# Padding behind every row instead of behind every block of a weight stream in DRAM

## The chip, the cores and the metric

The kernel runs on 8 cores of one Trainium2 chip. Each core has its own engines, its own on-chip memory (128 partitions), 16 DMA engines that bring data from DRAM, and its own copy of all inputs in DRAM. Nothing is exchanged between the cores. The metric is the device time of the slowest core in microseconds; less is better. Before the change the median of three runs is 805.33 us (804.88 to 808.05).

## The reference

One layer of a decoder for 512 tokens of width 2048, all in float32. Each of three parts is normalised first and added to the residual stream:

```
n = rms_norm(h, g_mix);  z = n @ w_in          # q | k | v | conv B | C | h | two gates
y_attn = sliding_window_sink_attention(q, k, v, sinks) @ w_attn_o    # 16 heads, window 128
y_conv = gated_short_conv(ch, cb, cc, conv_w) @ w_conv_o             # causal, width 3
h = h + (sigmoid(ga) * y_attn + sigmoid(gc) * y_conv) @ w_out
h = h + memory_cross_attention(rms_norm(h, g_xattn), rms_norm(mem, g_mem), w_xq, w_xkv, w_xo)
gu = rms_norm(h, g_ffn) @ w_gate_up            # D_FF = 5632
h = h + (silu(gate half) * up half) @ w_down
out = rms_norm(h, g_final)
```

The weights are some 260 MB, and every one of them is needed for every token.

## The kernel before

The 512 tokens are split over the cores, 64 to each, plus the 128 tokens before them as a halo for the attention window. So each core reads all weights once and multiplies 64 rows by them.

The host lays the weights out in the order in which they are used, as slots of 128 rows by 2048 numbers (`weight_slots`, line 1156). Two slots that follow each other are put side by side: row p of a block holds row p of the first slot and then row p of the second, 16384 bytes in all. The 128 rows of a block lie end to end in DRAM, 2097152 bytes, and behind each block stand PAD = 20864 unused numbers, 83456 bytes. `stored(n)` (line 124) is the view of the block that begins with slot n: 128 rows of 16384 bytes.

On the chip a ring of 16 slots receives them (`ring`, RING = 16, two slots to a load, PER = 2). SyncE issues all the loads from one loop: where a load would overwrite slots still in use, it first waits at line 338 until both have been given back, and then issues one DMA of 2 MB at line 346 from `stored(n)` into both slots of all 128 partitions. The last block is loaded in four pieces, the first slot by line 341 and the second in three parts by line 343. Three semaphores' families govern this: a load signals that it has landed, the engine that used a slot last gives it back, and TensorE waits for the landing ahead of a slot's first matmul. The same queue carries the core's own tokens (`h`), the halo (`x_halo`, line 349) and the memory tokens (`mem_rows`); ScalarE's queue carries the constants (rows of 417 numbers, 1668 bytes), the parameters and half of the output.

TensorE walks through the slots in order: q, k and v, convolution (lines 410, 443, 448, 462, 468), the two gates (line 385), the memory's keys and values in split precision (line 578, with VectorE and ScalarE making the parts from the ring), the projections of both branches and the output (lines 385, 397), cross-attention, and then the wide feed-forward part (lines 410 and 385), which fills the time from about 425 us on.

The lines that the change touches, all quoted from the kernel before:

```
PAD = 2 * 10432
weights_d = given("weights", [SLOTS // PER, P * PER * SLOT + PAD])
return weights_d[n // PER:n // PER + 1, 0:P * PER * SLOT].rearrange("a (p w) -> (a p) w", p=P)
return np.pad(twos, ((0, 0), (0, PAD)))
```

Of the kernel before, what the change touches and what calls it, by code (L numbers as in the profile page):

```python
# [33 lines left out]
P = 128  # L34
# [31 lines left out]
SLOT = 2048  # L66
RING = 16
PER = 2

PAD = 2 * 10432  # L70
S_Q = 0
S_KV = S_Q + D * NQ * HD // (P * SLOT)
S_CONV = S_KV + D * 2 * NKV * HD // (P * SLOT)
# [11 lines left out]
SLOTS = S_DOWN + FT  # L85
# [5 lines left out]
def group_width(i):  # L91
    return min(GROUP, FF - GROUP * i)
# [16 lines left out]
def build_program():  # L109
    nc = bass.Bass("TRN2", target_bir_lowering=False)  # L110

    def given(name, shape):
        return nc.dram_tensor(name, shape, F32, kind="ExternalInput").ap()
# [4 lines left out]
    consts_d = given("consts", [P, CONSTS])  # L118
    params_d = given("params", [P, 4 * KT + QH + TAPS * CT])
    g_final_d = given("g_final_halves", [2, D // 2 + P])  # L120
    weights_d = given("weights", [SLOTS // PER, P * PER * SLOT + PAD])

    def stored(n):
        return weights_d[n // PER:n // PER + 1, 0:P * PER * SLOT].rearrange("a (p w) -> (a p) w", p=P)
    out_d = nc.dram_tensor("out_folded", [P, D // 2], F32, kind="ExternalOutput").ap()

    with ExitStack() as ctx:
# [204 lines left out]
        @block.sync  # L332
        def _(sp):
            sp.dma_start(h[:, :], x_own_d).then_inc(s_x, 16)
            for n in range(0, SLOTS, PER):
                if n >= RING:
                    for i in range(PER):
                        sp.wait_ge(*used(n + i - RING))
                if n == SLOTS - PER:
                    before, last = stored(n)[:, 0:SLOT], stored(n)[:, SLOT:2 * SLOT]  # L340
                    sp.dma_start(slot(n), before).then_inc(s_loaded[n % RING // PER], 16)
                    for (lo, hi), signal in zip(LAST_PIECES, s_last):
                        sp.dma_start(*(w.rearrange("p (h w) -> p h w", h=2)[:, :, lo:hi] for w in (slot(n + 1), last))
                                     ).then_inc(signal, 16)
                    continue
                sp.dma_start(ring[:, n % RING:n % RING + PER, :].rearrange("p a w -> p (a w)"), stored(n)  # L346
                             ).then_inc(s_loaded[n % RING // PER], 16)
                if n == 0:
                    sp.dma_start(x_halo[:, :], x_halo_d).then_inc(s_halo, 16)
                if n == RING:  # L350

                    sp.wait_ge(s_haloT, 4)
                    for mt in range(MT):
                        sp.dma_start(mem_rows[mt][:, :], mem_d[mt]).then_inc(s_mem[mt], 16)
            sp.wait_ge(s_y, 1)
            sp.dma_start(out_d[:, 0:BANK], y[:, 0:BANK]).then_inc(s_out[0], 16)
            sp.wait_ge(s_out[0], 16)
# [766 lines left out]
def folded_rows(w):  # L1124

    rows, cols = w.shape
    return w.reshape(2, rows // (2 * P), P, cols).transpose(1, 0, 2, 3).reshape(rows // P, P, cols)


def slots_of(tiles):  # L1130

    k, _, cols = tiles.shape
    per = SLOT // cols
    return tiles.reshape(k // per, per, P, cols).transpose(0, 2, 1, 3).reshape(k // per, P, SLOT)


def weight_slots(w_in, w_attn_o, w_conv_o, w_out, w_xq, w_xkv, w_xo, w_gate_up, w_down):

    kv, c0 = NQ * HD, NQ * HD + 2 * NKV * HD
    tiles = folded_rows(w_in)  # L1140
    parts = [slots_of(tiles[:, :, 0:kv]), slots_of(tiles[:, :, kv:c0])]
    cb, cc, ch = (slots_of(tiles[:, :, c0 + CONV * i:c0 + CONV * i + CONV]) for i in range(3))
    parts += [np.stack([cc, ch], axis=1).reshape(-1, P, SLOT), cb]
    ga = c0 + 3 * CONV
    parts += [tiles[:, :, ga:ga + D], tiles[:, :, ga + D:ga + 2 * D], slots_of(folded_rows(w_xkv)), folded_rows(w_conv_o)]

    parts.append(w_attn_o.reshape(2, 2, 2, 2, HD, D).transpose(0, 3, 2, 1, 4, 5).reshape(CT, P, D))
    parts += [folded_rows(w_out), slots_of(folded_rows(w_xq)), w_xo.reshape(XH, XHD, D)]
    gu = folded_rows(w_gate_up)
    for i in range(GROUPS):  # L1150
        for c in (GROUP * i, FF + GROUP * i):
            parts.append(slots_of(gu[:, :, c:c + group_width(i)]))
    for i in range(GROUPS):
        parts.append(folded_rows(w_down[GROUP * i:GROUP * i + group_width(i)]))
    slots = np.concatenate(parts, axis=0)
    twos = slots.reshape(SLOTS // PER, PER, P, SLOT).transpose(0, 2, 1, 3).reshape(SLOTS // PER, P * PER * SLOT)
    return np.pad(twos, ((0, 0), (0, PAD)))


def fold(rows):  # L1160
# [65 lines left out]
```

## Time and profile before

| what | value |
|---|---|
| median of three runs | 805.33 us (804.88 to 808.05) |
| the profiled execution's own time | 806.65 us |
| its span (first to last instruction, slowest core, core 1) | 805.1 us |
| TensorE busy | 628.7 us, 78% of the span |
| VectorE, ScalarE busy | 88.6 us (11%), 70.0 us (9%) |
| DMA, mean rate over the span | 329 GB/s, 263.99 MB read |
| chain that ended last | DMA into the ring 65%, TensorE 32% |

The profile is of one execution on the chip. The span goes from the first to the last instruction of the slowest core; the execution's own time holds in addition what lies around it. "Busy" is the time in which an engine works on an instruction. The chain that ended last is followed back from the last instruction, at each step to what released it. The time of a load in it counts from its issue to its landing, and so includes its wait behind earlier loads in the queue.

### The profile page before, as it was taken

Reading aid. Unit: us, or ns where it says so; the run is one execution under the profiler, and the core shown is the slowest. Engines: PE = TensorE matmul, PEld = TensorE weight load, DVE = VectorE, ACT = ScalarE, POOL = GpSimd, SP = SyncE. Lnnn points to the kernel's source line nnn. Section 1 sums busy time; section 2 is a strip of 40 time slices with the busy share of each in tenths; the row PEclk is TensorE's granted clock in tenths of the full one; section 3 lists DMA queues with packets and bytes.
Section 4 is the critical chain, followed back from the end, with each engine's and each line's share of the span. In section 5 each row is a group of like instructions: output and inputs, shape, how many; then the busy total and the mean of one; then the engine's idle time right before and its main releaser. Section 6 shows DMA issues by size and latency. Waiting matters only on the chain.

```text
span 805.1 us, 6788 instructions; the slowest of 8 cores (800.7 to 805.1 us)
## 1 busy us (share of the span) xinstructions
PE 628.7 (78%) x2662; PEld 257.9 (32%) x2662; DVE 88.6 (11%) x195; ACT 70.0 (9%) x134; POOL 0.2 (0%) x4
## 2 busy tenths in 40 slices
PE   3799888767879999997897766867666678687777
PEld 1343233223228853533432222212222243222223
DVE  1203000302006640102100000000000001000001
ACT  2003010202013310103110000000000000000000
POOL 0000000000000000000000000000000000000000
PEclk9999998998777888889797898899999989878787
DMA  9999999999999999999999999999999999999991
GB/s 273 328 334 331 330 331 339 334 339 342 336 340 337 341 335 341 337 336 341 337 340 340 339 337 339 339 339 338 341 339 337 341 339 339 339 341 341 341 324 67
DMA packets 19858, 264.95 MB, mean 329 GB/s; under 512 B 2290, under 2 KB 2930, under 8 KB 3572
## 3 DMA queue, kind: packets, MB, share of 16 engines
q1 hardware_dynamic: 19392, 263.99, 97.0%
q10 hardware_dynamic: 436, 0.53, 0.2%
q8 instruction: 22, 0.36, 0.2%
q14 instruction: 8, 0.07, 0.0%
HBM read 263.99 MB, written 0.52 MB: 329 GB/s over the span
## 4 chain that ended last, share of the span: by engine, by line
DMA 65%; PE 32%; issue 1%; ACT 1%; DVE 1%; SPq 0%; DVEq 0%; ACTq 0%
DMA ring<-weights 65%; PE bank L385 11%; PE bank L578 6%; PE bank L410 5%; PE bank L397 2%; PE bank L448 2%; PE bank L462 2%; PE bank L443 1%; PE bank L468 1%; PE bank L561 1%; PE bank L655 0%; PE bank L544 0%; PE bank L717 0%; SPq L346 0%; ACT L860 0%
## 5 line engine op out<-in xcount | busy, mean ns | idle before, releaser
L410 PE MATMUL bank<-ring,x_t 128*64 128x512 f32 (+1 forms) x960 | 229.0, 628 | 95.5 <-DMA ring<-weights 88.6
L410 PEld LDWEIGHTS bank<-ring,x_t 128*64 128x64 f32 x960 | 84.7, 154 | 231.3 <-issue 227.1
L385 PE MATMUL bank<-ring,hid_t 128*64 128x512 f32 x344 | 97.7, 720 | 29.1 <-DMA ring<-weights 28.8
L385 PE MATMUL bank<-ring,x_t 128*64 128x512 f32 x256 | 70.8, 704 | 24.4 <-DMA ring<-weights 24.3
L385 PEld LDWEIGHTS bank<-ring,hid_t 128*64 128x64 f32 x344 | 31.4, 159 | 94.4 <-issue 94.3
L385 PEld LDWEIGHTS bank<-ring,x_t 128*64 128x64 f32 x256 | 23.1, 157 | 70.3 <-issue 70.2
L462 PE MATMUL bank<-ring,x_t 128*64 128x512 f32 x128 | 29.2, 598 | 3.3 <-DMA ring<-weights 3.2
L578 PE MATMUL bank<-w_hi,mem_hi 128*128 128x512 f32 x64 | 29.8, 465 | 1.7 <-DVE w_lo L1037 1.7
L385 PE MATMUL bank<-ring,merged_t 128*64 128x512 f32 x112 | 28.2, 668 | 0.4 <-ACT merged_t L736 0.4
L578 PE MATMUL bank<-w_hi,mem_lo 128*128 128x512 f32 x64 | 28.3, 442 | 0.0
L578 PE MATMUL bank<-w_lo,mem_hi 128*128 128x512 f32 x64 | 28.1, 439 | 0.0
L880 ACT ACTIVATE silu<-bank,stats 128x512 f32<-128x512 f32 (+1 forms) x6 | 3.9, 652 | 230.7 <-PE bank L410 230.7
L736 ACT ACTIVATE w_hi<-ring 128x512 fp32r<-128x512 f32 x32 | 19.9, 632 | 31.9 <-PE bank L578 31.9
L1037 DVE TENSOR_TENSOR w_lo<-ring,w_hi 128x512 fp32r<-128x512 f32 x32 | 20.5, 682 | 0.0
L1098 DVE SCALAR_TENSOR_TENSOR hid<-bank,stats,silu 128x512 f32<-128x512 f32 (+1 forms) x6 | 4.2, 706 | 139.0 <-PE bank L410 139.0
L1089 DVE COPY hid_t<-bank 128x512 f32<-128x512 f32 (+1 forms) x6 | 3.9, 647 | 122.3 <-PE bank L670 122.3
L385 PE MATMUL bank<-ring,conv_t 128*64 128x512 f32 x64 | 17.0, 700 | 0.0
L462 PEld LDWEIGHTS bank<-ring,x_t 128*64 128x64 f32 x128 | 9.3, 136 | 23.1 <-issue 23.1
L578 PEld LDWEIGHTS bank<-w_hi,mem_hi 128*128 128x128 f32 x64 | 14.2, 222 | 5.1 <-issue 2.9
L468 PE MATMUL bank<-ring,halo_t 128*32 128x512 f32 x128 | 15.4, 598 | 0.0
L578 PEld LDWEIGHTS bank<-w_lo,mem_hi 128*128 128x128 f32 x64 | 14.3, 224 | 3.0
L578 PEld LDWEIGHTS bank<-w_hi,mem_lo 128*128 128x128 f32 x64 | 14.2, 223 | 2.1
(186 smaller groups left out, 279.7 us busy)
## 6 DMA issues: line engine op xcount, KB each, us to landing
ring<-weights SPq DMA_DIRECT2D x123, 2048.0 KB, 44.9
mem_rows<-mem_rows SPq DMA_DIRECT2D x2, 1024.0 KB, 43.5
x_halo<-x_halo SPq DMA_DIRECT2D x1, 1024.0 KB, 15.5
ring<-weights SPq DMA_DIRECT2D x1, 1024.0 KB, 39.0
h<-x_own SPq DMA_DIRECT2D x1, 512.0 KB, 5.9
ring<-weights SPq DMA_DIRECT2D x1, 512.0 KB, 39.9
ring<-weights SPq DMA_DIRECT2D x2, 256.0 KB, 37.4
out_folded<-y SPq DMA_DIRECT2D x1, 256.0 KB, 2.2
```

Of the source, the lines that this page charges most:

```text
L385: mm = nc.tensor.matmul(banks[c][half * T:half * T + T, :], left, slot(n)[:, col:col + BANK], start=first, stop=last)
L397: mm = nc.tensor.matmul(banks[c][half * T:half * T + T, :], left(k), slot(n + k)[:, col:col + BANK], start=k == first, stop=k == last)
L410: mm = nc.tensor.matmul(bk[half * T:half * T + T, 0:width], left(k), slot(n)[:, col:col + width], start=k == 0, stop=k == KT - 1)
L443: nc.tensor.matmul(bank[1][part * T:part * T + T, 0:NKV * HD], row(k), slot(n)[:, BANK * i + 256 * part:BANK * i + 256 * part + 256], star ...
L448: mm = nc.tensor.matmul(bank[6][:, :], halo_t[:, k, :], slot(n)[:, BANK * i:BANK * i + BANK], start=k == 0, stop=k == KT - 1)
L462: nc.tensor.matmul(bk[half * T:half * T + T, :], row(k), slot(m)[:, col:col + BANK], start=k == 0, stop=k == KT - 1)
L468: mm = nc.tensor.matmul(bank[3][32 * part:32 * part + 32, :], halo_t[:, k, HALO - 32:HALO], slot(m)[:, col:col + BANK], start=k == 0, stop ...
L561: mm = nc.tensor.transpose(bank[(0, 6)[k % 2]][:, mt * P:mt * P + P], mem_rows[mt][:, c * P:c * P + P], ident)
L578: mm = nc.tensor.matmul(xkv_bank[c][mt][:, :], rows, w[:, j % SPLITS, :], start=k == 0 and i == 0, stop=k == KT - 1 and i == 2)
L736: return nc.scalar.activation(out, src, ACT.Copy, scale=scale)
L1037: low = nc.vector.tensor_tensor(w_lo[:, j % SPLITS, :], slot(S_MEM + k // 2)[:, col:col + XW], w_hi[:, j % SPLITS, :], ALU.subtract)
L1098: nc.vector.scalar_tensor_tensor(hid[:, i % 2, 0:w], bank[(7, 6)[i % 2]][:, 0:w], rms[5], silu[:, i % 2, 0:w], ALU.mult, ALU.mult).then_in ...
```

## The change

Each row of a block, which holds a row of two slots, gets 272 unused numbers (1088 bytes) behind it. Rows of a block are then 17472 bytes apart instead of 16384, and blocks 2236416 bytes instead of 2180608. The padding behind the block goes. The tensor in DRAM gets a dimension of its own for the rows; the view that the loads use still has 128 rows of 16384 bytes. Nothing else is changed: no instruction, wait, slot or order.

```
-PAD = 2 * 10432
+PAD = 272
...
-    weights_d = given("weights", [SLOTS // PER, P * PER * SLOT + PAD])
+    weights_d = given("weights", [SLOTS // PER, P, PER * SLOT + PAD])
 
     def stored(n):
-        return weights_d[n // PER:n // PER + 1, 0:P * PER * SLOT].rearrange("a (p w) -> (a p) w", p=P)
+        return weights_d[n // PER, :, 0:PER * SLOT]
...
-    twos = slots.reshape(SLOTS // PER, PER, P, SLOT).transpose(0, 2, 1, 3).reshape(SLOTS // PER, P * PER * SLOT)
-    return np.pad(twos, ((0, 0), (0, PAD)))
+    twos = slots.reshape(SLOTS // PER, PER, P, SLOT).transpose(0, 2, 1, 3).reshape(SLOTS // PER, P, PER * SLOT)
+    return np.pad(twos, ((0, 0), (0, 0), (0, PAD)))
```

## Rows read from the trace of the kernel before

**Rows 1.** Each core: span, mean granted TensorE clock.

```profile
core 0: 804.4 us, clock 0.872
core 1: 805.1 us, clock 0.870
core 2: 801.0 us, clock 0.856
core 3: 801.0 us, clock 0.872
...
core 6: 800.7 us, clock 0.812
core 7: 802.1 us, clock 0.818
```

**Rows 2.** The page's DMA packets and queues: packets, MB, share of 16 engines.

```profile
DMA packets 19858, 264.95 MB, mean 329 GB/s; under 512 B 2290, under 2 KB 2930, under 8 KB 3572
...
q1 hardware_dynamic: 19392, 263.99, 97.0%
...
q8 instruction: 22, 0.36, 0.2%
q14 instruction: 8, 0.07, 0.0%
```

**Rows 3.** SyncE's waits; issues (count, KB each, us to landing); issue time, ns.

```profile
SPq L338 <- PE bank L410: 306.2, 106, 11.6
SPq L338 <- PE bank L385: 232.7, 87, 9.9
...
ring<-weights SPq DMA_DIRECT2D x123, 2048.0 KB, 44.9
...
h<-x_own SPq DMA_DIRECT2D x1, 512.0 KB, 5.9
...
consts_s<-consts ACTq DMA_DIRECT2D x1, 208.5 KB, 6.1
...
L346 SPq DMA_DIRECT2D ring<-weights x123: 327/328/1537, 1.5 to 745.3; - x123
```

**Rows 4.** TensorE's waits (us, times, longest): whole span; last row 240 to 400.

```profile
PE bank L410 <- DMA ring<-weights: 88.6, 42, 3.6
PE bank L385 <- DMA ring<-weights: 53.1, 29, 3.4
...
PE bank L649 <- DVE xp L1074: 4.7, 1, 4.7
```

**Rows 5.** DMA issues between 300 and 320 us.

```profile
ring<-weights SPq DMA_DIRECT2D x5, 2048.0 KB, 22.7
```

**Rows 6.** Core 1 by stretches: length, busy by engine, clock, DMA share, GB/s.

```profile
20.00:120.00 100.00, 88.19 (x455) 32.04 (x457) 14.15 (x55) 10.05 (x22) 0.00 (x0) 0.98 1.00 331
120.00:240.00 120.00, 92.23 (x384) 33.61 (x380) 12.25 (x19) 12.82 (x32) 0.00 (x0) 0.84 1.00 338
240.00:400.00 160.00, 149.38 (x644) 83.23 (x643) 46.40 (x88) 32.85 (x61) 0.00 (x0) 0.82 1.00 338
400.00:780.00 380.00, 274.88 (x1102) 99.13 (x1100) 10.63 (x21) 8.16 (x11) 0.00 (x0) 0.88 1.00 339
...
20.00:40.00 20.00, 14.79 (x68) 6.17 (x70) 5.65 (x18) 0.41 (x2) 0.00 (x0) 0.94 0.99 326
480.00:500.00 20.00, 13.98 (x48) 4.60 (x48) 0.75 (x1) 0.00 (x0) 0.00 (x0) 0.83 0.99 344
```

**Rows 7.** Core 6 by the same stretches, first and last.

```profile
20.00:120.00 100.00, 94.69 (x410) 31.54 (x410) 13.50 (x54) 8.04 (x19) 0.00 (x0) 0.82 1.00 333
...
400.00:780.00 380.00, 297.51 (x1118) 102.95 (x1118) 12.35 (x23) 8.89 (x13) 0.00 (x0) 0.80 1.00 339
```

**Rows 8.** GB/s of core 1 in 40 slices of 1 us, 0 to 40 us.

```profile
GB/s 0 0 125 333 456 194 277 235 268 285 369 243 234 298 295 401 360 344 328 410 328 279 311 360 295 360 393 279 360 360 328 311 246 426 246 311 344 360 328 295
```

**Rows 9.** The last landing on the chain: start, us, what.

```profile
739.24 45.14 DMA ring<-weights
```

## The prediction

> **What bounds the kernel now.** I read the times of the cores first, then the queues, then who waits for whom, then the rates by stage, then the chain. Core 6 ends first at 800.7 us and core 1 last at 805.1 [rows 1], so no single core is the story. Neighbours end close together: 0 and 1 at 804.4 and 805.1 us, 2 and 3 both at 801.0, 6 and 7 at 800.7 and 802.1. That fits a limit which two neighbours share, though no row shows such a thing directly.
>
> One queue moves nearly everything: 263.99 MB, and its packets fill 97% of the time of 16 DMA engines [rows 2]. The packet sizes say how a row travels. Of 19858 packets 3572 are under 8 KB, so 16286 are not. The 123 loads of 2048 KB with 128 rows each make 15744; the 8 KB rows (128 of the halo, 256 of the memory, 128 of the last block's first slot) and the 22 + 8 packets of the two instruction queues make 542 more, and the sum is 16286. So each row of 16384 B already goes as one packet, although the rows of a block lie end to end in DRAM.
>
> SyncE waits for 306.2 and 232.7 us at line 338 for two of TensorE's lines to give slots back, but a load takes 44.9 us from issue to landing [rows 3]. At 339 GB/s one load of 2.097 MB needs 6.2 us, so about seven are queued ahead of a new one. SyncE's waits are therefore off the path while that backlog lasts. TensorE in turn waits 88.6 and 53.1 us for weights, 142 us together; within the stretch 240 to 400 us its longest wait of all is 4.7 us, for VectorE [rows 4]. There the queue's backlog thins: loads issued from 300 to 320 us land after 22.7 us [rows 5]. This is the only stretch in which TensorE sets the pace, and DMA still runs at 338 GB/s through it [rows 6].
>
> By stage core 1 reads 331, 338, 338 and 339 GB/s at a DMA share of 1.00 [rows 6]; core 6 goes from 333 to 339 [rows 7]. The engines themselves can do more: single microseconds of the first 40 show 401, 410 and 426 GB/s [rows 8]. So the bound is what the memory side hands to 16 engines that always have work. The last landing on the chain takes 45.14 us from 739.24, to 784.38 us [rows 9], and then come some 21 us of work to the end of the span, on the last slots and the output, which the rate of the loads hardly touches.
>
> **The change, part by part.** *Instructions.* Line 124 gives a view with 128 rows before and after; the number of loads, their order, their waits and their semaphores stay. SyncE's 327 ns for an issue [rows 3] is off the path and doesn't grow by anything I can see: 0. The backlog covers it: even 1 us more for each load would be less than the 6.2 us that a load takes.
>
> *Packets.* A row stays 16384 B in one piece on both sides, so the count stays 19392 and the bytes 263.99 MB. Padding is never read. Cost 0.
>
> *Where blocks start.* Before, blocks are 2097152 + 83456 = 2180608 B apart; after, 128 x 17472 = 2236416 B. The new distance is a multiple of 8192, the old one of 512. With loads landing out of step by microseconds this is the smallest of the terms; I take 0 and leave it inside the bounds below.
>
> *Where rows start.* This is the change proper. Before, rows of a block start 16384 B apart, so all 16 engines that start together stand at the same place modulo 16384. After, they start 17472 B apart, 1088 B further on per row, spread over all of that span. If engines that stand at like addresses hinder one another, the trace should show it worst while they are still in step. It shows a trace of that: 331 GB/s in 20 to 120 us against 339 after 400 us on core 1, 333 against 339 on core 6 [rows 6, 7]. Were the whole difference cured, core 1 would save 100 x (1 - 331/339) = 2.4 us, then 120 x (1 - 338/339) = 0.4 and 160 x (1 - 338/339) = 0.5: 3.2 us. Part of that early stretch has other loads in it (halo, memory rows in 8 KB rows), so from 0 to -3.2 us; I take -1.5. Once the engines have drifted apart they already stand at unlike addresses, which is why I expect no more after that. The bound on the far side is the best rate that the trace shows over 20 us, 344 GB/s [rows 6]: the four stages move 33.1 + 40.6 + 54.1 + 128.8 = 256.6 MB in 760 us, and at 344 GB/s this would take 745.8 us, -14.2 us.
>
> *Alignment.* 17472 = 273 x 64. Every row used to start on a multiple of 512 B; now only a multiple of 64 is kept by all. If the read side works in whole pieces of g bytes, a row that starts off a piece touches one piece more. For g = 256 three rows in four do, 65 pieces for 64: 0.75/64 = 1.17% of about 780 us of reading, +9.1 us. For g = 128 it is 0.5/128 = 0.39%, +3.0 us; for g = 512, 0.875/32 = 2.7%, +21 us; for g = 64 nothing. No row here prices it. The nearest, 1668 B rows of the constants, land in 6.1 us beside a 512 KB load in 5.9 us [rows 3], both from a queue that was just filling, and show no large penalty. I take +1.5 us, near the zero end, as the rates say that time goes to waiting on memory and not to handling pieces inside an engine.
>
> The Trainium skill (DMA: Bandwidth & Descriptors, How a descriptor splits into AXI transactions) speaks against the change: a transaction has to start at a multiple of 256 B, and bytes fetched ahead of a descriptor's start are thrown away but still take beats. By that rule the mean waste is (0 + 64 + 128 + 192)/4 = 96 B of 16384, 0.59%, an estimate of +4.6 us if those beats are what binds. The 426 GB/s of single microseconds [rows 8] says that an engine's beats are not the bound at 339, so the rule may hold and cost nothing.
>
> *Sum.* -1.5 + 1.5 = 0 on the profiled execution's 806.65 us (span 805.1 and 1.55 around it). That execution is 1.3 us over the median of 805.33, so the forecast against the median is 805.3 us.
>
> **Rivals.**
> *Rows spread out read faster throughout.* Mechanism: engines at like offsets fall behind one another all the time, not only at first; unlike starts lift the rate to what the best windows show. For it: 20 us windows go from 326 to 344 GB/s [rows 6], which a fixed limit would not do. Against: the engines drift anyway and the rate after 400 us stands at 339 on cores 1 and 6 alike. Time: 805.3 - 14.2 = 791 us at the full 344, 798 at half. TensorE would not eat this: by 400 us the lead is 7 us, less than the 22.7 us of backlog left in the tightest place [rows 5]. The Trainium skill (DMA: Bandwidth & Descriptors, Latency and other measured facts) says that row pitches of megabytes at powers of two slow DMA, that 4 KiB of padding cured it where 192 B did not, and names contiguous tiles as the other cure; the tiles here are contiguous before the change, so by that rule this rival gains nothing, and no row here shows such a pitch.
>
> *Rows off their boundary cost one piece more.* Place: the read of each of the 15744 rows; price +9.1 us for pieces of 256 B; it decides from the point where the memory side counts pieces rather than bytes used. For it: reading is the bound, so any surplus goes to the end undiminished. Against: the rows of the constants. Time 814 us; with the waste alone (0.59%) 810 us; 826 for pieces of 512 B.
>
> *The change doesn't do what it says.* If the new view were cut into shorter pieces, the packet count would rise from 19392. Rows are one packet now with no gap between them, so a gap gives no reason to cut. If rows went as two pieces of 8 KB, nothing here prices it; I give it a few per cent inside the slower case.
>
> **How the numbers follow.** A measurement of this kernel can tell about 0.5%, 4 us. Forecast, no change that can be told (801.3 to 809.3 us): 0.41. Faster throughout, about 791 to 801 us: 0.30. Slower by pieces, about 810 to 826 us: 0.29, the uncertain packet shape included. The likeliest one's own range is 802 to 809 us. The range for 8 in 10 reaches to the 344 GB/s end and to the 256 B price with a little for the spread of medians: 791 to 816 us.
>
> **What would show it.** The mean GB/s of the stages 400 to 780 us decides: 338 to 340 means no effect, 342 or more the first rival, 335 or less the second. Gain at the start only would show as over 335 GB/s in 20 to 120 us with the later rate unchanged. The queue must keep 19392 packets and 263.99 MB; more packets means that the view was cut. TensorE's waits for weights should move by what the span moves, and the work after the last landing should stay near 21 us. I am wrong if the rate moves by over 1% either way, above all if it moves evenly from the first stage to the last.

## The result and the profile after

The changed kernel takes 811.49 us (median of six runs, 809.91 to 814.21) against 805.3 us of the kernel before in the same job: a ratio of 1.0074, 95% interval 1.0058 to 1.0089. It is slower by 6.2 us. The profiled execution took 810.43 us, 3.8 us more than that of before.

What the queue moves is the same to the packet. The page's packet line and the queue with the weights (packets, MB, share of 16 engines), after:

```profile
DMA packets 19858, 264.95 MB, mean 328 GB/s; under 512 B 2290, under 2 KB 2930, under 8 KB 3572
...
q1 hardware_dynamic: 19392, 263.99, 97.5%
```

Count, bytes and sizes are those of [rows 2]. The view was not cut into shorter pieces. The packets fill 97.5% of a longer span where they filled 97.0%, so the same packets take longer.

SyncE's issues (ns: least, median, most) and its longest wait, then TensorE's two longest waits for weights, after:

```profile
L346 SPq DMA_DIRECT2D ring<-weights x123: 327/328/2320, 1.5 to 751.0; - x123
...
SPq L338 <- PE bank L410: 304.0, 106, 11.4
```

```profile
PE bank L410 <- DMA ring<-weights: 74.3, 45, 3.1
PE bank L385 <- DMA ring<-weights: 49.5, 31, 3.7
```

The issue still takes 328 ns and the wait is that of [rows 3]. TensorE waits less for weights than in [rows 4], 124 us for 142: this is a different core (4 for 1), with its own course of the clock, so these waits don't show the loss. The rates by stage do. Core 4 of after (the slowest), then core 6, stretches with length, busy time by engine, granted clock, DMA share, GB/s:

```profile
20.00:120.00 100.00, 89.29 (x454) 32.89 (x454) 14.16 (x55) 10.05 (x22) 0.00 (x0) 0.97 1.00 327
120.00:240.00 120.00, 97.03 (x368) 33.17 (x365) 12.24 (x19) 11.28 (x28) 0.00 (x0) 0.77 1.00 334
240.00:400.00 160.00, 140.36 (x632) 81.07 (x630) 44.01 (x84) 32.93 (x59) 0.00 (x0) 0.86 0.99 333
400.00:780.00 380.00, 295.76 (x1124) 102.94 (x1122) 13.04 (x24) 9.61 (x15) 0.00 (x0) 0.80 1.00 337
```

```profile
20.00:120.00 100.00, 89.27 (x458) 32.37 (x454) 14.14 (x55) 10.27 (x24) 0.00 (x0) 0.98 1.00 332
...
400.00:780.00 380.00, 296.05 (x1118) 102.14 (x1114) 12.90 (x24) 9.61 (x15) 0.00 (x0) 0.81 1.00 338
```

Core 1 of before had 331, 338, 338 and 339 [rows 6], core 6 went from 333 to 339 [rows 7]. As a mean over all eight cores of each profile the four stages fall from 332.6, 336.0, 338.3 and 339.3 GB/s to 330.5, 334.3, 335.3 and 337.9, that is by 0.6, 0.5, 0.9 and 0.4%. Weighted with their lengths (100, 120, 160 and 380 us) these are 0.6 + 0.6 + 1.4 + 1.5 = 4.1 us, and the profiled executions differ by 3.8. So the loss lies in the read rate, from the first stage to the last, and in no stall of its own.

The chain's end on core 4 of after (start, us, what):

```profile
750.95 44.03 DMA ring<-weights
...
795.12 5.37 PE bank L385 x24
```

This landing on the chain ends at 794.98 us, and 13.9 us follow, for 20.7 us behind [rows 9]. The two chains leave the stream at different loads: core 1 of before had more matmuls left behind its landing. The sum over stages above is the better account.

### The profile page after: what moved, and what is told of

It is laid out like the page before. It is cut to its first block, busy times and chain, and to the rows that moved or that the text cites. A ratio compares the mean times of both kernels' runs of the same rounds, so it can differ in the third digit from the quotient of the medians.

```text
span 808.9 us, 6788 instructions; the slowest of 8 cores (803.8 to 808.9 us)
## 1 busy us (share of the span) xinstructions
PE 645.6 (80%) x2662; PEld 259.4 (32%) x2662; DVE 88.6 (11%) x195; ACT 69.9 (9%) x134; POOL 0.2 (0%) x4
## 3 DMA queue, kind: packets, MB, share of 16 engines
q1 hardware_dynamic: 19392, 263.99, 97.5%
## 4 chain that ended last, share of the span: by engine, by line
DMA 70%; PE 27%; DVE 1%; issue 1%; ACT 1%; SPq 0%; DVEq 0%; ACTq 0%
DMA ring<-weights 70%; PE bank L385 7%; PE bank L578 6%; PE bank L410 5%; PE bank L448 2%; PE bank L462 2%; PE bank L397 2%; PE bank L443 1%; PE bank L468 1%; PE bank L561 1%; PE bank L655 0%; SPq L346 0%; PE bank L544 0%; PE bank L717 0%; ACT L860 0%
## 5 line engine op out<-in xcount | busy, mean ns | idle before, releaser
L410 PE MATMUL bank<-ring,x_t 128*64 128x512 f32 (+1 forms) x960 | 241.4, 657 | 81.8 <-DMA ring<-weights 74.3
L410 PEld LDWEIGHTS bank<-ring,x_t 128*64 128x64 f32 x960 | 86.3, 158 | 228.0 <-issue 222.1
L385 PE MATMUL bank<-ring,hid_t 128*64 128x512 f32 x344 | 99.5, 732 | 28.4 <-DMA ring<-weights 28.4
L385 PE MATMUL bank<-ring,x_t 128*64 128x512 f32 x256 | 76.9, 756 | 17.5 <-DMA ring<-weights 17.4
L385 PEld LDWEIGHTS bank<-ring,x_t 128*64 128x64 f32 x256 | 23.7, 166 | 68.9 <-issue 68.9
L462 PE MATMUL bank<-ring,x_t 128*64 128x512 f32 x128 | 29.2, 598 | 3.6 <-DMA ring<-weights 3.6
L462 PEld LDWEIGHTS bank<-ring,x_t 128*64 128x64 f32 x128 | 9.3, 136 | 23.4 <-issue 23.4
L385 PEld LDWEIGHTS bank<-ring,merged_t 128*64 128x64 f32 x112 | 9.3, 149 | 21.0 <-issue 21.0
L448 PE MATMUL bank<-ring,halo_t 128*128 128x512 f32 x32 | 15.3, 619 | 0.0
```

The lines of the kernel that those rows point to most:

```text
L385: mm = nc.tensor.matmul(banks[c][half * T:half * T + T, :], left, slot(n)[:, col:col + BANK], start=first, stop=last)
L410: mm = nc.tensor.matmul(bk[half * T:half * T + T, 0:width], left(k), slot(n)[:, col:col + width], start=k == 0, stop=k == KT - 1)
L448: mm = nc.tensor.matmul(bank[6][:, :], halo_t[:, k, :], slot(n)[:, BANK * i:BANK * i + BANK], start=k == 0, stop=k == KT - 1)
L462: nc.tensor.matmul(bk[half * T:half * T + T, :], row(k), slot(m)[:, col:col + BANK], start=k == 0, stop=k == KT - 1)
```

## The experiments

They were measured in four groups, here called jobs. Each ratio is to the kernel before on the same chip in the same job. The kernel before itself took 791.6 to 797.3 us in these four jobs and 805.3 when the change was first measured, so ratios are compared and not times.

| rows start | rows apart | blocks apart | ratio to before | 95% interval |
|---|---|---|---|---|
| before: multiples of 512 | 16384 | 2180608 | 1 | |
| the change: 0, 64, 128, 192 in turn | 17472 | 2236416 | 1.0074, 1.0053, 1.0049 | 1.0058-1.0089, 1.0035-1.0070, 1.0034-1.0064 |
| multiples of 1024 | 17408 | 2228224 | 1.0004 | 0.9988-1.0021 |
| 0, 128 in turn | 17536 | 2244608 | 1.0000 | 0.9987-1.0013 |
| 0, 64, 128, 192 in turn | 17728 | 2269184 | 1.0018 | 1.0006-1.0030 |
| all at 64, end to end | 16384 | 2180608 | 1.0159 | 1.0133-1.0186 |
| all at 128, end to end | 16384 | 2180608 | 1.0118 | 1.0097-1.0138 |
| all at 192, end to end | 16384 | 2180608 | 1.0157 | 1.0134-1.0179 |
| all at 256, end to end | 16384 | 2180608 | 0.9992 | 0.9980-1.0005 |
| all at 64, gaps | 17408 | 2228224 | 1.0050 | 1.0032-1.0067 |
| all at 128, gaps | 17408 | 2228224 | 1.0041 | 1.0028-1.0054 |
| multiples of 8192, end to end | 16384 | 2097152 | 1.0070 | 1.0042-1.0097 |
| multiples of 8192, end to end | 16384 | 2236416 | 1.0023 | 1.0008-1.0039 |
| multiples of 8192, end to end | 16384 | 2244608 | 0.9998 | 0.9986-1.0010 |
| the change's rows | 17472 | 2244608 | 1.0027 | 1.0014-1.0041 |
| multiples of 1024 | 17408 | 2236416 | 0.9986 | 0.9974-0.9997 |

"Start" is the place of a row's first byte past a multiple of 256 bytes, except where a larger multiple is named. It is counted from the start of the tensor, whose own address no view shows; that a move by 64, 128 or 192 bytes costs and one by 256 doesn't fits an address on a multiple of 256. Of the seventeen 95% intervals here about one can miss by chance, so an effect of 0.2% that rests on a single row is weak.

**First job: which of three things costs.** The change with another padding:

```
-PAD = 272
+PAD = 256
```

> The change with 1024 unused bytes behind every row in place of 1088: rows 17408 bytes apart, every one on a multiple of 1024, still with a gap behind each and still spread modulo 16384. Theory A (rows that start off a multiple of 256 bytes cost): 804 to 807 us, the kernel before. Theory B (gaps between rows, or the spread of the engines' addresses, cost): 810 to 813 us, as after the change. Theory C (the distance of the blocks costs; here 2228224 bytes, a multiple of 131072): 810 us or more.

Measured 1.0004. Rows with gaps between them, spread modulo 16384, lose nothing while they start on a boundary. Theory B (gaps or spread cost) falls, and theory C shows no price for this distance. The hope of the opposite sign, that the spread helps, is not borne out either.

The kernel before, moved by 64 bytes:

```
+SHIFT = 16
...
-        return weights_d[n // PER:n // PER + 1, 0:P * PER * SLOT].rearrange(...)
+        return weights_d[n // PER:n // PER + 1, SHIFT:SHIFT + P * PER * SLOT].rearrange(...)
...
-    return np.pad(twos, ((0, 0), (0, PAD)))
+    return np.pad(twos, ((0, 0), (SHIFT, PAD - SHIFT)))
```

> The kernel before with every block moved 64 bytes on: no gaps between rows, blocks 2180608 bytes apart as before, but each row starts 64 bytes behind a multiple of 512. Theory A, paid by bytes fetched ahead of the start: 64 of 16384 is 0.39%, +3 us, 808 us. Theory A, paid by pieces of 256 bytes: 65 for 64 in every row, 1.56% of 780 us, +12 us, 817 us. Theories B and C: 805 us.

Measured 1.0159, close to the price of one piece of 256 bytes in 64 for every row (1.56%) and four times the bytes ahead of the start (0.39%). The start of a row matters, by itself and with nothing else changed.

No padding, and the padding of the new block distance, both with rows end to end:

```
-PAD = 2 * 10432
+PAD = 0
```

> No padding at all: rows end to end, blocks end to end, 2097152 bytes apart. Theory C (the old distance of the blocks was worth something): over 809 us. Theories A and B: 804 to 807 us.

```
-PAD = 2 * 10432
+PAD = 34816
```

> The kernel before with 139264 bytes behind each block, which puts the blocks 2236416 bytes apart as the change does, rows end to end and on multiples of 8192. Theory C (that distance costs): 810 to 813 us. Theories A and B: 804 to 807 us.

Measured 1.0070 and 1.0023. Both intervals exclude 1: with rows end to end the distance between blocks matters too, by 0.7% where blocks lie end to end and by 0.2% at the change's distance. Theory C holds for the first; for the second it wanted 0.6% or more. Spans and mean granted clocks of the profiled execution without padding show how its cores part:

```profile
core 0: 789.3 us, clock 0.898
core 1: 789.0 us, clock 0.906
core 2: 796.4 us, clock 0.861
core 3: 796.2 us, clock 0.860
```

Cores 0 and 1 end early together and 2 and 3 late together, much as neighbours do in [rows 1]. But each is one execution. In another execution without padding core 0 ended at 790.8 us and core 1 at 797.2, so neighbours need not keep company. What recurs is the spread: in the six executions without padding the last core ended 7.3 to 11.3 us behind the first, for 2.7 to 8.3 us in the kernel before, and the mean over all cores rose by 0.43% where the slowest core's time rose by 0.70%. In the profiled execution the rate hardly shows the loss: from 400 to 700 us the cores read 344.0 GB/s on average, and 344.1 with rows 17408 bytes apart in the same job. Core 2, the slowest in both, without padding and with those rows (columns as above):

```profile
400.00:700.00 300.00, 229.98 (x918) 82.37 (x918) 11.01 (x21) 8.16 (x11) 0.00 (x0) 0.85 1.00 344
```

```profile
400.00:700.00 300.00, 230.93 (x928) 83.01 (x929) 10.97 (x21) 8.16 (x11) 0.00 (x0) 0.85 1.00 344
```

What makes the loss without padding stays open.

**Second job: which boundary.** The same move by 128, 192 and 256 bytes (SHIFT = 32, 48, 64), and the change with PAD = 288, 1152 bytes behind each row:

> The kernel before with every block moved 128 bytes on, rows end to end; the move by 64 bytes took 1.59% more. Theory A1 (each row off a multiple of 256 bytes costs one piece of 256 more, wherever in the piece it starts): ratio 1.016. Theory A2 (only rows off a multiple of 128 bytes cost): 1.000. Theory A3 (bytes fetched ahead of the start, at the price that 64 bytes had): 1.03.

> The kernel before with every block moved 192 bytes on. Theory A1: ratio 1.016. Theory A2: 1.016, as 192 is off a multiple of 128. Theory A3: 1.048.

> The kernel before with every block moved 256 bytes on. Theories A1 to A3: ratio 1.000. If the boundary that matters is 512 bytes, or if it is the move as such that costs: 1.016.

> The change with 1152 unused bytes behind every row in place of 1088: rows 17536 bytes apart, all on multiples of 128, every second one off a multiple of 256, none of them 64 bytes off. Theory A1: half the rows pay one piece of 64, 0.78%, ratio 1.008. Theory A2: 1.000. Were a row pitch near 17.5 KB bad for another reason than its boundaries: about 1.007, as the change had.

Measured 1.0118, 1.0157, 0.9992 and 1.0000. The boundary is 256 bytes: at 256 everything is back. Neither the bytes ahead of the start (A3 wanted 1.03 and 1.048) nor 128 (A2 wanted 1.000 for a move by 128) explains the first two; A1 comes nearest, and 128 is cheaper than it says. The last kernel, however, contradicts A1: with half the rows at 128 and gaps between them nothing was lost. A pitch near 17.5 KB is then not bad in itself.

The stretches 400 to 700 us (columns as above) of the kernels moved by 64, 128 and 256 bytes, each on its slowest core:

```profile
400.00:700.00 300.00, 225.59 (x898) 80.64 (x896) 10.37 (x20) 8.16 (x11) 0.00 (x0) 0.84 0.98 341
```

```profile
400.00:700.00 300.00, 230.32 (x910) 82.48 (x910) 10.95 (x21) 8.16 (x11) 0.00 (x0) 0.83 0.98 340
```

```profile
400.00:700.00 300.00, 216.99 (x904) 80.30 (x900) 9.89 (x17) 6.68 (x9) 0.00 (x0) 0.90 1.00 344
```

What to see is the DMA share: 0.98 at 64 and 128 bytes, 1.00 at 256. The first of the three ran on another chip than the other two; there the kernel with rows 17408 bytes apart has 1.00 and 344 GB/s as well. A row occupies an engine for share x 16 x 16384 B / rate, about 753 ns at 64 bytes and 762 ns at 256. The packets are not longer; the engines stand idle for 2% of the time between them. The changed kernel has a share of 0.99 to 1.00 in every stage and lower rates than the kernel before, so it loses in another way: its packets are longer.

**Third job: gaps and boundaries together.** Rows 17408 bytes apart (which cost nothing), moved on by 64 and by 128 bytes:

```
-PAD = 272
+PAD = 256
+SHIFT = 16        # 32 in the second kernel
...
-        return weights_d[n // PER, :, 0:PER * SLOT]
+        return weights_d[n // PER, :, SHIFT:SHIFT + PER * SLOT]
...
-    return np.pad(twos, ((0, 0), (0, 0), (0, PAD)))
+    return np.pad(twos, ((0, 0), (0, 0), (SHIFT, PAD - SHIFT)))
```

> Rows 17408 bytes apart (1024 unused behind each, a ratio of 1.000 by itself), and every row 64 bytes on from a multiple of 1024. Theory G (a row that starts on an odd multiple of 64 costs some 1.5%, one on a multiple of 128 nothing as long as a gap lies between rows): 1.015. Theory H (it is the start of a whole load that has to be on a multiple of 256, the single rows don't matter): also 1.016, as the load starts there too. If gaps between the rows make all boundaries harmless and the change lost by its pitch: 1.000.

> The same with every row 128 bytes on. Theory G: 1.000. Theory H: 1.012, as the move by 128 bytes had with rows end to end. Theory F (each row's own start matters, gap or not, at 128 bytes as well): 1.012, but then the rows 17536 bytes apart should have had 1.006 and had 1.000.

Measured 1.0050 and 1.0041. Every theory missed a size here: with gaps a start off the boundary costs a third of what it costs with rows end to end, and 64 and 128 bytes cost alike. Stretch 400 to 700 us at 64 bytes with gaps, and the queue's line of this kernel and of the one at 64 bytes end to end:

```profile
400.00:700.00 300.00, 242.44 (x928) 85.38 (x926) 12.49 (x24) 9.61 (x15) 0.00 (x0) 0.79 1.00 340
```

```profile
q1 hardware_dynamic: 19392, 263.99, 97.4%
```

```profile
q1 hardware_dynamic: 19392, 263.99, 95.1%
```

With gaps the share is 1.00 (97.4% over the span for 95.1%) and the idle time is gone. So the loss has two forms. With gaps, where every row is off a boundary, the reading itself takes 0.4 to 0.5% longer; where such rows lie end to end, engines idle between packets. The change shows the first form.

Another pitch with the same starts, PAD = 336, and the change on this chip:

> The change with 1344 unused bytes behind every row in place of 1088: rows 17728 bytes apart, 277 times 64, so that half of the rows again start on odd multiples of 64. Theory G: 1.007, as the change. Theory H: 1.000, as each load still starts on a multiple of 128 x 64 = 8192. If the change lost by its own pitch of 17472 for some other reason: 1.000.

> The change itself, beside the three others on one chip. Theory G: 1.007 to 1.008. Theory H: the loads' starts are on multiples of 8192, so 1.000, against the 1.0074 measured before; something else would then have to explain that.

Measured 1.0018 and 1.0053. Theory G (1.007) is too high for the first, and theory H (1.000) falls with the second, whose loads all start on multiples of 8192. Both have the starts 0, 64, 128 and 192 in turn, so three rows in four off the boundary. By the two runs above that would be (0.50 + 0.41 + 0.50)/4 = 0.35%, an estimate that takes 192 to cost what 64 does (not tried with gaps) and the price to grow with the number of such rows. One lies below that and the other above. The same estimate gives rows 17536 bytes apart 0.41/2 = 0.2%, and they measured 1.0000 with an interval to 1.0013. So the starts decide whether there is a loss to pay, but a sum over rows doesn't give its size to better than some 0.2%.

**Fourth job: the distance of the blocks.** The change's rows with 8192 bytes more behind each block; rows on boundaries with the same 8192 bytes, which gives them the change's distance; end-to-end rows at the other distance (PAD = 36864 in the kernel before); and the change.

```
-PAD = 272
+PAD = 272          # 256 in the second kernel
+BEHIND = 2048
...
-    weights_d = given("weights", [SLOTS // PER, P, PER * SLOT + PAD])
+    weights_d = given("weights", [SLOTS // PER, P * (PER * SLOT + PAD) + BEHIND])
...
```

> The change with 8192 unused bytes more behind each block: rows as the change has them, 17472 bytes apart, blocks 2244608 bytes apart, which the rows of 17536 bytes had (ratio 1.000). Theory J (the loss is rows off boundaries, about 0.35%, plus the distance of 2236416 bytes, about 0.2%): 1.0035, some 0.2% under the change beside it. Theory K (it is all the rows' starts and pitch, the blocks' distance is nothing): the same as the change, 1.005 to 1.007.

> Rows 17408 bytes apart, all on multiples of 1024 (ratio 1.000 by itself), with 8192 unused bytes behind each block, so that blocks are 2236416 bytes apart as in the change. Theory J: 1.002. Theory K: 1.000.

> Rows end to end, 147456 bytes behind each block, blocks 2244608 bytes apart. With 139264 behind it was 1.0023. Theory J (2236416 is worse than 2244608): 1.000. Theory K: whatever end-to-end rows have at such distances, the same 1.002 as with 139264.

> The change itself, as the mark for the three beside it: 1.005 to 1.007 by either theory.

Measured 1.0027, 0.9986, 0.9998 and 1.0049. With the other distance the change's rows lose 0.27% and not 0.49%, and end-to-end rows lose nothing where they lost 0.23%: both as theory J says. But rows on boundaries at the very distance of the change lost nothing (0.9986, J wanted 1.002). So the distance has no price that holds for every layout; that it acts together with the rows in the block is one reading and not shown. The difference of 0.22% between the change and its twin stands against half widths of their intervals of 0.14 and 0.15, about 0.20 when the two are combined, so it is likely and not settled. What the second kernel does show is the cause in the change: it has gaps, and the change's block distance and packets, but every row starts on a boundary, and the loss of 0.49% is gone. Its pitch differs by 64 bytes, which explains nothing by itself: rows 17408 bytes apart lost once they were moved off the boundary, and rows 17536 bytes apart lost nothing.

## Why the prediction was wrong

*The forecast.* It was 805.3 us, no change, with 801.3 to 809.3 us for the likeliest case. Measured were 811.49 us, outside that and in the band of 810 to 826 us that had a chance of 0.29. The range for 8 in 10, 791 to 816 us, holds it only because it was drawn wide enough for both rivals.

*What bounds the kernel.* Borne out where it counts here: in the change and in the moved rows the time went with the read rate. With no padding, in the one execution profiled, the loss didn't show in the rate from 400 to 700 us.

*Instructions and packets, 0.* Right: the same packets, bytes and issue times.

*Where blocks start, taken as 0.* Not safe. For rows end to end no padding costs 0.70% and the change's distance 0.2%, so the reason that was given, that loads out of step make it the smallest of the terms, doesn't hold in general. In the change some 0.2%, 1.8 us, goes with it by the last job, with the reservation made there.

*Where rows start, taken as -1.5 us.* Not borne out. Rows 17408 bytes apart stand at 16 different places modulo 16384 and had 1.0004, and 0.9986 with 8192 bytes behind each block, so a gain of 0.1% is the most that a run here hints at. The early stage that the spread was to cure stayed behind: 330.5 GB/s in 20 to 120 us against 337.9 after 400 us, where it had been 332.6 against 339.3 (means of the cores). Why the early rate is lower no run here looked for.

*Alignment, taken as +1.5 us.* This is the step that failed: a term that was named and then sized near zero with no row that priced it. The boundary was the one named first, 256 bytes. But the size rested on a landing of 6.1 us for the constants and on the argument that time goes to waiting on memory and not to handling pieces. The landing could not speak: the constants came in while the queue was filling, and a price of half a per cent is not to be seen in one landing. The argument didn't make the term small either: as reading is the bound, a boundary's cost shows in full wherever it is paid, and at a share of 1.00 the same packets took longer. With the other terms near zero, the change lost 0.74, 0.53 and 0.49% in its three measurements, 6.0 us of 805.3 in the first, and rows on boundaries under the same conditions lost nothing.

How the loss divides is less sure. The estimate for the starts of rows, 0.35% or 2.8 us of 800, and the 0.2% that went with the distance come to 0.55%, near the second and third of these. But the 0.2% was read off the third itself, and the estimate fails for rows 17536 bytes apart. The first is 1.5 us above the sum, in the job with the slowest kernel before, and that rest was not explained.

*The rivals.* The second one had the side and the place. Its price by whole pieces, +9.1 us, is too high for rows with gaps. Rows end to end come near that price at 64 and 192 bytes (1.59 and 1.57% for 1.56%) and not at 128 (1.18%), and they pay it as idle time. The measured 811.49 us lies between its 810 and its 814. The first rival, a better rate, fell with the result itself. The third, shorter pieces, fell with the packet count.

*The rule that spoke against the change.* The Trainium skill (DMA: Bandwidth & Descriptors, How a descriptor splits into AXI transactions) has each transaction start at a multiple of 256 B and lets the bytes ahead of a row's start cost beats. The runs agree on the boundary: 64, 128 and 192 bytes cost, 256 doesn't. They show no price that grows with the bytes ahead, which would be 0.39% at 64 and 0.78% at 128; measured are 0.50 and 0.41% with gaps and 1.59 and 1.18% without. The estimate of +4.6 us from it was nearer than the term that I took. I set it aside with the 426 GB/s of single microseconds [rows 8]. That row doesn't carry this: from its seventeenth value on they are all whole multiples of 16.4 GB/s, one packet of 16384 B in a microsecond (426 is 26 of them), so a peak says how many packets were counted in a slice and not how fast the engines can go. And a peak would say nothing on what a surplus does when the memory side is full.

*What would show it.* The mark was set at 335 GB/s or less in 400 to 780 us for the second rival. The loss came with 337.9, at the lower edge of the 338 to 340 that were to mean no effect. The rate fell by 0.4 to 0.9% in every stage, less than the 1% that was to show the prediction wrong. At 339 GB/s a change of 0.5% is 1.7 GB/s, so marks that far apart could not tell.

## What to carry to other kernels

Where a stream from DRAM bounds a kernel, put every row that a DMA reads on a multiple of 256 bytes; padding that breaks this cost up to 0.74% here, and the spread of addresses brought 0.14% at best. (One layout with every second row 128 bytes off lost nothing, so measure before taking padding out.) Try the padding behind large blocks as a parameter of its own, against none at all, and don't expect one distance to serve every row pitch. Where reading is the bound, a surplus of half a per cent goes to the end undiminished, and a term of that size should not be put at zero because nothing in the trace prices it.

## What the runs showed of the hardware that was not expected

Rows off the 256-byte boundary have two prices. Where all rows are off it with gaps between them, the reading takes 0.4 to 0.5% longer at a DMA share of 1.00. With rows end to end the loss is 1.2 to 1.6%, and it is idle time between packets, a share of 0.98 at 64 and 128 bytes and 0.99 at 192. Why end-to-end rows leave engines idle was not tried.

Blocks of 2 MB laid end to end are 0.70% slower than with 83456 bytes between them. Part of it is a wider spread of the cores, 7.3 to 11.3 us between first and last; which cores are late changes from one execution to the next.

One kernel took 805.3 us in the first measurement and 791.6, 792.5, 797.3 and 794.2 us in four jobs on four chips. Whether the chip or the job makes this isn't shown. A difference of half a per cent can be read only beside the kernel before on the same chip in the same job.
